# Attention scores of a pass issued behind its conv blocks in a hybrid encoder layer, value matmuls placed by their scores, and one input load on another queue

## The edit

Four things in the planner and one queue:

- For every pass but the first, `first` is 1 us behind all main blocks that are neither up nor dn, and the 10 in the gap's numerator becomes 30.
- When a score is placed, its PV is due 7.3 us (pass 0), 10.3 us (pass 1) or 16.3 us (from pass 2 on) after the planned end of that score, and M one microsecond after the fourth PV's due time.
- A score that would be placed less than 4.3 us behind the end of the last score is put off, with the scores behind it.
- At the last stage the planner's time jumps by 8 us.
- XS for pass 2 goes on SP's list at the same planned time and signals its own semaphore xs2, which ScalarE's norm of that pass waits for.

```diff
@@ Plan.__init__
+        self.scores = 0.0
@@ Plan.pe
+        if kind == "S":
+            self.scores = end
+            lag = (7.3, 10.3, 16.3)[min(key[0], 2)]
+            self.later(end + lag, 0.3, "PV", *key)
+            if key[2] == 3:
+                self.later(end + lag + 1.0, 0.3, "M", *key[:2])
@@ Plan.next_timed
+        elif label[0] == "S" and self.now < self.scores + 4.3:
+            self.timed = [(max(a, self.scores + 4.3 + 0.1 * i) if k[0] == "S" else a, n, d, k)
+                          for i, (a, n, d, k) in enumerate([(at, _, dur, label)] + self.timed)]
+            self.timed.sort()
@@ Plan.lay
+            if p == self.NP:
+                self.now += 8.0
...
-                first = begin + sum(m[0] for m in mains[:6]) + 1.0
-                gap = max(5.0, (begin + length + 10.0 - 32.0 - first) / n) if p else 5.5
+                ahead = [m[0] for m in mains if m[1][0] not in ("up", "dn")] if p else [m[0] for m in mains[:6]]
+                first = begin + sum(ahead) + 1.0
+                gap = max(5.0, (begin + length + 30.0 - 32.0 - first) / n) if p else 5.5
...
-                    lag = 17.0 if p else 8.0
-                    self.later(at + lag, 0.3, "PV", p, t, j)
-                    if j == 3:
-                        self.later(at + lag + 1.0, 0.3, "M", p, t)
...
-                        self.put("pool", at - 13.0, "XS", p + 1, s)
+                        self.put("sp" if p == 1 else "pool", at - 13.0, "XS", p + 1, s)
@@ x_src
-            return stage, ("xs", (p, s))
+            return stage, ("xs2" if p == 2 else "xs", (p, s))
@@ pool_program, XS
-                if (p, s) == (2, 0):
-                    e.wait_ge(*on("ov", (0, 2)))
-                else:
-                    e.wait_ge(*on("xn", (p, s - 1) if s else (p - 1, plan.tiles(p - 1) - 1)))
+                e.wait_ge(*on("xn", (p, s - 1) if s else (p - 1, plan.tiles(p - 1) - 1)))
@@ sp_program
+            def XS(p, s):
+
+                if s == 0:
+                    e.wait_ge(*on("ov", (0, 2)))
+                else:
+                    e.wait_ge(*on("xn", (p, s - 1)))
+                e.dma_start(out=stage[:], in_=x_rows(p, s)).then_inc(*did("xs2", (p, s), 16))
...
-            go = dict(A=A, G=G_, kv=kv, pt=pt, pm=pm)
+            go = dict(A=A, G=G_, kv=kv, pt=pt, pm=pm, XS=XS)
```

## What the kernel has to compute

```python
def layer(h):                                   # h (rows, 1024)
    b, c, u, q, k, v = split(rms(h) @ w_in)     # 512 each for b, c, u, q; 128 each for k and v
    y_conv = b * dwconv3(c * u)                 # causal, width 3
    # 8 query heads, 2 key heads of 64; a query sees its own chunk of 64, two before it, 16 meta rows
    s = q @ k.T / 8 + bias                      # and one learned sink per head
    y_attn = softmax_with_sink(s) @ v
    h = h + concat(rms(y_conv), rms(y_attn)) @ w_out
    h = h + relu(rms(h) @ w_up) ** 2 @ w_down   # 4096 hidden columns
    return h                                    # the outputs are rms(h), the last k and v, the conv state
```

## Where the time went without the edit

| what | value |
|---|---|
| median of 3 runs | 3036.5 us |
| lowest of them | 3033.54 us |
| the profiled execution | 3034.57 us, its span on the slowest core 3033.0 us |
| spans of the 8 cores | 3010.6 to 3033.0 us |
| busy in the span: PE, PEld | 2781.4 us (92%), 1288.2 us (42%) |
| DVE, ACT, POOL | 1803.0 us (59%), 1165.8 us (38%), 264.8 us (9%) |
| ring loads | 272 of 1 MB, 6.8 us to landing (median) |

### One profiled run, no edit

The page is one execution under the profiler, slowest core; times in us unless marked ns, Lnnn a source line. Parts: engine busy times, 40 slices in busy tenths (PEclk is TensorE's granted clock), DMA queues, the critical chain, the costliest instruction groups (busy, mean ns, idle before and its releaser), DMA issues.

```text
span 3033.0 us, 51792 instructions; the slowest of 8 cores (3010.6 to 3033.0 us)
## 1 busy us (share of the span) xinstructions
PE 2781.4 (92%) x15241; PEld 1288.2 (42%) x15525; DVE 1803.0 (59%) x3101; ACT 1165.8 (38%) x3035; POOL 264.8 (9%) x487
## 2 busy tenths in 40 slices
PE   5577899899999999999998999999999999999997
PEld 3344344344444434444443444434444444444544
DVE  5574474756656475665747566564756657474542
ACT  3452434434343343434334343433434343442322
POOL 2000001000000100001010000101000000100001
PEclk8698999999999999999999999999999999999999
DMA  9999566455565545555555556555555556545546
GB/s 172 118 152 199 146 166 190 108 161 148 159 159 147 190 127 153 154 153 166 148 188 128 147 161 153 165 139 184 142 146 163 153 167 167 182 105 150 161 148 221
DMA packets 358394, 476.78 MB, mean 157 GB/s; under 512 B 272760, under 2 KB 298976, under 8 KB 323312
## 3 DMA queue, kind: packets, MB, share of 16 engines
q0 software_dynamic: 90896, 403.70, 44.8%
q1 hardware_dynamic: 267232, 69.75, 15.2%
HBM read 399.32 MB, written 50.83 MB: 148 GB/s over the span
## 4 chain that ended last, share of the span: by engine, by line
PE 63%; DVE 16%; issue 7%; ACT 6%; DMA 6%; DVEq 1%; ACTq 0%; POOL 0%; another core or an unknown queue 0%; SPq 0%; POOLq 0%
PE p_bank L792 22%; PE p_bank L806 22%; PE p_bank L566 9%; ACT p_SS L975 3%; PE p_bank L766 3%; DVE s_stat L1140 3%; DVE p_SS L1137 3%; PE p_bank L775 2%; DVE s_tmp L1122 2%; DVE s_PP L1157 2%; DMA s_ring<-w_s 1%; DMA s_stage<-xp 1%; DMA s_PT<-s_PP 1%; DMA s_h1nT<-s_xb 1%; PE p_OO L724 1%
## 5 line engine op out<-in xcount | busy, mean ns | idle before, releaser
L792 PE MATMUL p_bank<-s_h1nT,s_ring 128*128 128x512 bf16 (+2 forms) x4247 | 935.4, 370 | 35.5 <-DVE s_xh L1175 12.5
L806 PE MATMUL p_bank<-s_ring,s_hidT 128*128 128x512 bf16 (+1 forms) x4077 | 920.7, 382 | 9.9 <-DMA s_ring<-w_s 2.2
L806 PEld LDWEIGHTS p_bank<-s_ring,s_hidT 128*128 128x128 bf16 (+1 forms) x4160 | 401.9, 99 | 481.6 <-issue 20.2
L792 PEld LDWEIGHTS p_bank<-s_h1nT,s_ring 128*128 128x128 bf16 x4352 | 406.3, 98 | 455.2 <-issue 31.0
L566 PE MATMUL p_bank<-s_xsT,s_WIN 128*128 128x512 bf16 (+2 forms) x2252 | 503.7, 375 | 16.3 <-DVE s_xh L1204 8.1
L1194 DVE TENSOR_TENSOR s_hidT<-s_rt 128x512 bf16<-128x512 f32 (+2 forms) x544 | 353.3, 660 | 245.7 <-ACT s_rt L1009 243.8
L975 ACT ACTIVATE p_SS<-p_SS,s_stat 128x273 f32<-128x273 f32 (+1 forms) x520 | 237.6, 457 | 640.8 <-DVE s_stat L1140 640.8
L1009 ACT ACTIVATE s_rt<-p_bank 128x512 f32<-128x512 f32 (+2 forms) x544 | 304.9, 575 | 430.8 <-PE p_bank L792 375.7
L566 PEld LDWEIGHTS p_bank<-s_xsT,s_WIN 128*128 128x128 bf16 x2312 | 220.2, 99 | 254.2 <-issue 26.3
L1261 POOL DMA_DIRECT2D s_ring<-w_s x272 | 144.0, 531 | 2098.2 <-PE p_bank L792 1305.1
L1204 DVE TENSOR_TENSOR s_xh<-p_bank,s_xh 128x512 f32<-128x512 f32 (+1 forms) x260 | 178.1, 685 | 181.9 <-PE p_bank L806 181.6
(11 more groups left out here) (132 smaller groups left out, 1791.0 us busy)
## 6 DMA issues: line engine op xcount, KB each, us to landing
s_ring<-w_s POOLq DMA_DIRECT2D x272, 1024.0 KB, 6.8
yp<-s_xh POOLq DMA_DIRECT2D x64, 512.0 KB, 6.7
s_stage<-xp POOLq DMA_DIRECT2D x58, 512.0 KB, 5.8
s_xh<-xp POOLq DMA_DIRECT2D x58, 512.0 KB, 7.4
w_s<-wup POOLq DMA_DIRECT2D x8, 1024.0 KB, 75.2
w_s<-wdn POOLq DMA_DIRECT2D x8, 1024.0 KB, 49.4
s_WIN<-win POOLq DMA_DIRECT2D x6, 768.0 KB, 40.0
s_PT<-s_PP SPq DMA_TRANSPOSE x232, 4.3
```

The lines of the kernel that those rows point to most:

```text
L792: ins = e.matmul(out[:, 0:T], lhsT=ring[n % 4][:, k, (f % 4) * 128:(f % 4) * 128 + 128], rhs=h1nT[:, k, 0:T], start=(k == 0), stop=(k == 7))
L806: ins = e.matmul(out[0:m, :], lhsT=hidT[:, f, s * 128:s * 128 + m], rhs=ring[(n + f // 8) % 4][:, f % 8, :], start=(f == 0), stop=(f == 15))
```

## On the chip

New time over old: 0.9888, so faster.

The changed kernel took 2999.07 us (median of 4 runs) against 3035.02 us for the kernel before on the same chip: a ratio of 0.9888, 95% interval 0.9852 to 0.9924. That is 1.1% faster, less than the 2% that counts as a difference. Its profiled execution took 2994.85 us with a span of 2992.6 us, so 40.4 us less than the span before. Executions in which one die shows a lower clock from end to end count in the medians but not in the ratios, and of the one profile of that kind (the change without the moved scores) only the cores of the other die are read.

What follows compares the result with a forecast made beforehand. TensorE bounds it at nearly full clock, with some 8.6 us of waits per pass to win. 3034.6 - 62 (14 passes) + 4 (early) + 6 (end) = 2983 us; own range 2960 to 3008, wider range 2940 to 3040.

Steps and rivals of the forecast that it cites:

- early stages: Pass 1 up to and behind its wait for a ring load, and the start of pass 2: together +4 us, from -12 to +15.
- steady passes: Passes 2 to 15, with scores moved behind the conv blocks: -4.4 us per pass, -62 us over 14 passes.
- the end: Pass 16: the last score and merge come later, so the norm behind them ends after the last MLP could begin: +6 us.
- zc waits: Matmuls summing the convolution's squares wait for ScalarE: from 2.75 to 0.25 per pass, -2.5 us.
- The scores: Score matmuls wait for the softmax of the pair before: 1.6 us per pass against 2.5, -0.9.
- The value matmuls: Placed by the planned end of their score, they take half of the sporadic waits away: -0.3 us per pass.
- rival 2: VectorE becomes the bound in the MLP; scores wait 2.5 us more per pass, clock unchanged: about 3035 us, chance 0.16.
- the clock: With fewer waits TensorE's clock falls less often, busy time per pass going from 168.6 towards 167.9: -0.7 us.
- The load: Pass 2's x by SyncE ends ScalarE's stall behind TensorE's 10.1 us score wait in pass 1; not taken as won.
- Rival 1: All waits go in passes 2 to 15: -6.4 us in 14 passes, -90; 2945 us, chance 0.20.
- Rival 3: Pass ends come late: tile 3's late transposes delay additions, so next first blocks find no bank; 3053 to 3116 us, chance 0.08.
- Rival 4: SyncE's load of x is as late as GpSimd's and the 10.1 us stall stays: 2993 us, chance 0.06.

## Afterwards

### Why the prediction was right or wrong

The forecast was 2983 us, the result 2999, inside the range and within 2%, on the side that the forecast named. By spans, the profiled executions lie 40.4 us apart, and the sum said 51.6 (14 times 4.4, less the 4 and the 6 given back). Of the 11.2 us that are missing the early stages cost 14.1; the steady passes and the end gave 2.9 back. Step by step:

- **Steady passes: right in size, partly for other reasons.** Forecast -4.4 a pass; measured -4.6 on the slowest core and -4.2 in medians over the cores. The zc waits went wholly (-2.75; taken -2.5). The scores gave -1.5 where I took -0.9 (32.4 to 13.1 us in 13 passes); moving them alone gives -0.4 of it (27.3 us). The value matmuls gave -0.27, as taken, but not by their lag: without it they wait 0.5 us in 13 passes, and with it and the old due times 6.8. The size came out by luck. Not foreseen was the wait of a down block for the square, +1.13 a pass (0.4 to 15.1 us), behind an input norm in VectorE's list: a small form of rival 2, VectorE in the MLP. Others of under 0.5 a pass came and went, and the waits together fell by 3.7 a pass (95.7 - 47.3 over 13). For the clock I took -0.7, from a misreading: pass 13's 167.56 us has 904 matmul records for 921 weight loads, so it is not all of the work. With 921 records and a clock of 1.00, pass 2 of the changed kernel is busy 168.54. In 13 equal stretches of the slowest core the granted clock reads 1.00 eight times, 0.99 four times and 0.98 once before, 1.00 eleven times and 0.99 twice after: 0.3% of 175 us, about -0.5 by rounded numbers. Busy time can't decide it, nor was 8.6 us per pass a sound reading of what could be won, since the trace of before has 11727 matmul records there and the one after 11962.
- **The value matmuls and the spacing as helpers: nearly nothing.** Without both, passes take 172.8 us and not 172.5; without the moved scores they bring nothing.
- **The early stages: the term that failed.** I put the start of pass 3 at -0.4 us (+4, and -4.4 for pass 2). It came 13.7 later. On the slowest cores: the gate +6.6 (292.4 to 299.0) where I took -4; behind it +19.8 (31.6 to 51.4) where I took +15; pass 2 -12.7 where I took -7 and -4.4. The mis-sized term is the gate: 10.6 of the 14.1 us of this error are there. "Four loads out of the software queue" moved it by some 2 us in the kernel before (290.0 to 287.7, and 289.5 to 287.3 with the moved scores), less than it differs under one order of work (286.1 to 295.1). In medians over the cores the gate came 4.7 us later, which that scatter covers, with 17 us more behind it. That behind the gate is the part shown: 31.5 to 32.1 us with the old order, 35.6 to 36.6 with spacing, 48.9 to 53.3 with the new due times of pass 1 too, in every kernel of the table. The gate itself lay between 284.3 and 296.5 us and follows none of the edits cleanly: with the load back on GpSimd it landed at 284.3 in one variant of the changed kernel and at 295.1 and 296.5 in two others. Why is open.
- **The load.** That the 10.1 us stall would go was right (ScalarE's longest wait for stage 11.52 to 0.88), and that it would be waited away at the ring was right as well. The waits at the ring were mostly at down blocks (35.1 us) and less at L803 (11.2), which the text named.
- **The end: right.** +6 forecast; 226.5 against 220.9 us, with a wait of 10.07 us at the place named. Undoing it alone gives 5 us back in that stretch.
- **Rivals.** Rival 1 fell: scores and the square still wait 2.2 us a pass. Rival 2 fell, but for the 1.13 us. Rival 3 fell: the waits of a pass's first blocks for the last additions, 3.0 us before, are absent from the view; a kindred one at L786 for the same additions costs 0.4 a pass (5.7 us). Rival 4 gave a time nearer the result (2993) for a wrong reason: the stall did go.

So the changed kernel won 59.7 us where it meant to and gave back 13.7 before the third pass and 5.6 at the end. Moving only the scores of passes 2 to 15 keeps the first and pays neither: 2974.87 us in the best variant (with SyncE's load and early value matmuls), whose interval ends at 0.9805, below the changed kernel's 0.9852.

### To carry to other kernels

A schedule rule that helps the steady passes is not owed to the first and the last: where a stage is gated by a transfer, work put later lands behind the gate and is paid in full (17 us here), while work in front of it was free. When a wait is taken away in a stage whose DMA engines are full, look first for the transfer that ends next; here 10 us of stall became ring waits with no change in time. And read the price from the stretch behind the gate, which repeated within a few us, and not from the moment of the gate, which differed by 9 us under one order of work. A trace that lacks matmul records makes busy time too short: compare the records with the weight loads before a busy time is taken for the work.

### What was not expected of the hardware

- The x loads by SyncE landed in 10.5 us in a stretch with the DMA engines full (medians over the cores), while GpSimd's took 18.7; but the transposes on SyncE's queue went from 16.5 to 20.2 us, and the total stayed.
- Bringing the start of pass 1 forward by 3.9 us (137.8 to 133.9) did not move the landing of the eleventh ring load (286.8 to 286.1): as far as the scatter of the gate lets one tell, the transfers set the pace in that stretch and TensorE does not.
- With the same order of work up to there, the gate landed at 286.1 and 295.1 us in two kernels on two chips; within one profile it spread over the cores by 5.8 to 23.7 us (281.5 to 293.6 in the kernel before).
